# One silu in place of a sigmoid and a product in the expert stage of a decoder layer

### What is the reference?

```python
D_MODEL = 1024
D_EXPERT = 512
N_EXPERTS = 32
TOP_K = 2
MOE_BLOCK = 128
...
    def expert_block(args):
        xblk, ex = args
        hid = jax.nn.silu(xblk @ w_gate[ex]) * (xblk @ w_up[ex])
        return hid @ w_down[ex]
```

### What was edited?

ScalarE applies silu to the gate half in PSUM and writes straight into the hidden buffer, after a wait that the hidden buffer has been read by the transposes of the expert before; VectorE multiplies that by the up half, in place. The sigmoid's own buffer, the first product, its semaphore and the two waits around it go.

```diff
@@ class Kind
-                self.sig = m.sb(f"sig_{f}", [P, 2, FE // 2])
...
-                self.gated = m.sem(f"gated_{f}")
@@ scalar
             def sigmoid(B, e, half):
                 act.wait_ge(B.used, U * e + 4 * half + 4)
                 wait(act, B.hidden, 2 * e - 1 + half)
-                act.activation(B.sig[:, half, :], ps_gu[:, half, 0, :], ACT.Sigmoid).then_inc(B.sigged, 1)
+                wait(act, B.h_turned, 2 * e - 1 + half)
+                act.activation(B.hid[:, half, :], ps_gu[:, half, 0, :], ACT.Silu).then_inc(B.sigged, 1)
@@ vector
             def hidden(B, e, half):
 
                 dve.wait_ge(B.sigged, 2 * e + half + 1)
-                wait(dve, B.h_turned, 2 * e - 1 + half)
-                dve.tensor_tensor(B.hid[:, half, :], B.sig[:, half, :], ps_gu[:, half, 0, :], ALU.mult).then_inc(B.gated, 1)
-                dve.wait_ge(B.gated, 2 * e + half + 1)
                 dve.tensor_tensor(B.hid[:, half, :], B.hid[:, half, :], ps_gu[:, half, 1, :], ALU.mult).then_inc(B.hidden, 1)
...
             def skip_x(e):
-                dve.sem_inc(X.gated, 2)
                 dve.sem_inc(X.hidden, 2)
```

### What did one profiled run look like?

One profiled execution on the slowest core, in us unless ns is written; L12 is line 12 of the kernel. 1 busy time (PEld: TensorE's weight loads), 2 busy tenths in 40 slices (PEclk: granted clock), 3 DMA queues, 4 the chain that ended last, 5 costly groups with the idle time before them and its releaser, 6 DMA issues. The chain is left out here.

```text
span 2850.2 us, 39614 instructions
## 1 busy us (share of the span) xinstructions
PE 2515.5 (88%) x13479; PEld 2149.9 (75%) x13480; DVE 1266.9 (44%) x1733; ACT 1015.4 (36%) x1671; POOL 366.9 (13%) x445
## 2 busy tenths in 40 slices
PE   7999998978999999986999993067998999998997
PEld 7999998976888888864888872046777777776775
DVE  3334442114332522215444442266566656657562
ACT  4321111213332422223222220065565655556552
POOL 1000000001121211000000000412111121112120
PEclk9999999988999999997999995579999999999998
DMA  8877655649555664526444436078778886769672
GB/s 310 301 276 258 233 202 185 249 171 335 189 164 189 207 197 165 196 91 227 158 149 146 152 118 217 6 244 291 231 268 266 278 275 219 268 216 328 222 263 69
DMA packets 232528, 607.82 MB, mean 213 GB/s; under 512 B 34070, under 2 KB 77278, under 8 KB 218294
## 3 DMA queue, kind: packets, MB, share of 16 engines
q1 hardware_dynamic: 194278, 487.23, 48.7%
q0 software_dynamic: 32384, 113.40, 12.8%
q10 hardware_dynamic: 5776, 5.98, 0.6%
HBM read 487.58 MB, written 155.00 MB: 225 GB/s over the span
## 5 line engine op out<-in xcount | busy, mean ns | idle before, releaser
L517 PE MATMUL proj_acc<-proj_w_hi,proj_xs 128*128 128x384 f32 (+1 forms) x2176 | 448.6, 325 | 15.0 <-DMA proj_xs<-xT 12.1
L2057 DVE TENSOR_TENSOR moe_gu_lo<-raw_gu,moe_gu_hi 128x1024 fp32r<-128x1024 f32 x256 | 305.9, 1221 | 217.4 <-ACT moe_gu_hi L1978 216.0
L840 PE MATMUL attn_gate_ps<-attn_w_hi,attn_xs 128*128 128x512 f32 x1088 | 373.0, 415 | 8.9 <-DVE attn_w_lo L957 8.4
L517 PEld LDWEIGHTS proj_acc<-proj_w_hi,proj_xs 128*128 128x128 f32 x2176 | 368.2, 191 | 15.8 <-issue 12.4
L1909 PE MATMUL moe_gu<-moe_gu_hi,moe_xT_m 128*128 128x512 f32 x1024 | 351.1, 415 | 29.8 <-DVEq L2091 17.7
L1978 ACT ACTIVATE moe_gu_hi<-raw_gu 128x1024 fp32r<-128x1024 f32 x256 | 264.1, 1054 | 160.4 <-DMA moe_counts<-counts 73.0
L1909 PEld LDWEIGHTS moe_gu<-moe_gu_hi,moe_xT_m 128*128 128x128 f32 x1024 | 201.8, 197 | 84.6 <-DVE moe_d_lo L2057 23.7
L517 PE MATMUL proj_acc<-proj_w_lo,proj_xs 128*128 128x384 f32 (+1 forms) x1088 | 264.0, 324 | 0.0
L840 PEld LDWEIGHTS attn_gate_ps<-attn_w_hi,attn_xs 128*128 128x128 f32 x1088 | 207.0, 195 | 52.3 <-issue 10.0
L840 PE MATMUL attn_gate_ps<-attn_w_lo,attn_xs 128*128 128x512 f32 x544 | 225.4, 414 | 0.0
L1909 PE MATMUL moe_gu<-moe_gu_lo,moe_xT_m 128*128 128x512 f32 x512 | 209.7, 410 | 0.0
(11 more groups left out here) (262 smaller groups left out, 3833.8 us busy)
## 6 DMA issues: line engine op xcount, KB each, us to landing
raw_gu<-w_gate SPq DMA_DIRECT2D x64, 1024.0 KB, 5.4
raw_gu<-w_up SPq DMA_DIRECT2D x64, 1024.0 KB, 8.0
raw_d<-w_down SPq DMA_DIRECT2D x64, 1024.0 KB, 12.9
proj_xs<-xT SPq DMA_DIRECT2D x51, 1024.0 KB, 5.2
attn_xs<-xT SPq DMA_DIRECT2D x34, 1024.0 KB, 5.0
xT<-proj_xs SPq DMA_DIRECT2D x17, 1024.0 KB, 4.9
proj_w_raw<-w_in POOLq DMA_DIRECT2D x24, 384.0 KB, 7.9
proj_xin<-x SPq DMA_DIRECT2D x17, 512.0 KB, 5.7
```

The lines of the kernel that those rows point to most:

```text
L517: last = pe.matmul(acc[:, q, b, 0:nb], xs[:, q, xp, c, :], w[:, c, b * nb:(b + 1) * nb], start=(c == 0 and i == 0), stop=(c == KC - 1 and ...
L840: last = pe.matmul(ps_gate[:, half, :], xs[:, tile % 2, part, c, :], w[:, half, c, :], start=(i % PER == 0), stop=(i % PER == PER - 1))
L2057: dve.tensor_tensor(lo, raw, hi.bitcast(F32), ALU.subtract).then_inc(w_lo, 1)
```

### What were the times without the change?

| | us |
|---|---|
| time, median of 3 runs | 2842.51 (2841.44 to 2842.92) |
| the profiled execution | 2851.75, span 2850.2 |
| TensorE matmuls busy | 2515.5 (88% of the span) |
| VectorE busy | 1266.9 (44%) |
| ScalarE busy | 1015.4 (36%) |
| sigmoid of a half block, ScalarE, 128x256 | 0.385 each, x64 for M, x30 for X |
| first product (sigmoid times gate), VectorE | 0.42 each, x94 |
| second product (times up), VectorE | 0.42 each, x94 |

### Faster or slower?

Change in run time: -0.58%.

The changed kernel is faster: ratio to the kernel before 0.9942 (95% interval 0.9925 to 0.9958). Of the 2842.5 us before, that is 16.5 us (12 to 21 us). The medians of 20 runs each were 2833.1 us after and 2848.1 us before. Runs of one kernel differ by up to 1%, so the ratio is the number to hold on to. The profiled execution took 2831.41 us (span 2829.9 us), where it took 2851.75 us before.

A forecast was written before the change was run, and what follows sets the result against it. The prediction had TensorE setting the expert stage's pace, except where weights arrive late. Of a 17 x 0.44 = 7.5 us ceiling, two thirds kept gave some 5 us: 2842.5 - 5 = 2837.5 us, range 2832 to 2843 us.

The forecast's parts named there:

- The range: Whole kernel: the time was to lie between 2832 and 2843 us, around a forecast of 2837.5 us.
- The saving per late half: Expert stage, late weights: one product fewer shortens the step from late split to TensorE's transposes by 0.44 us, 17 times.
- A part was lost: Where the next expert also waits for weights, earlier transposes only lengthen that wait; two thirds kept, some 5 us.
- a ceiling: Expert stage: the most the change could win at the 17 late waits, 17 x 0.44 = 7.5 us.
- The X passes: Passes with no splits between: taken as having weights in time, removed products off the path, nothing won.
- The sum: Late experts: 17 x 0.44 = 7.5 us, two thirds kept, some 5 us, taken off 2842.5 us.
- The danger that silu would need a function table: ScalarE's 94 activations: two table switches each, about 200 us, perhaps half showing, some 2940 us; 8% for slower by over 0.2%.
- VectorE's lighter load: Experiments' rival: gain from 94 products of 0.42 us removed anywhere; about 5 us left with 32 removed, ratio 0.998; no chance given.

### Why was the prediction wrong in size and right in direction?

Each expert has an M pass, its first block of rows, and some an X pass ahead of it; each pass has two hidden halves, 0 and 1. The main cause of the measured 16.5 us: VectorE hands hidden half 0 of the M pass to TensorE 0.45 us earlier in the 17 experts whose weights land late, and TensorE's shorter idleness both ends the pass earlier and leaves it less often at half clock. With a throwaway product put back ahead of every hidden half but this one, the ratio to the kernel before was 0.9938 (0.9915 to 0.9961), the whole gain. The size of the two shares comes from the time and mean granted clock of each run. With the changed kernel TensorE was granted half clock for 324.4 us, before for 344.7 us (means of 32 and 82 runs); half of the 20.3 us is 10.1 us. What is left of the time fell from 2681.0 to 2673.7 us, which is 7.3 us. So the clock's share is about 10 of 17 us, if every slow microsecond delays the end. In 12 and 25 runs beside each other on one chip it was less: 12.7 us less at half clock, so 6.4 us, and 5.2 us in what is left.

The traces put the difference into the expert stage. From its first gate and up matmul to TensorE's last, 960.5 us passed before and 940.5 us after (943.9 us in a second profile); of these TensorE had half clock for 47 and 30 us (30 again), and ahead of the stage for 280 and 277 us. Single profiles scatter: in four kernels that hand this half over as late as before or later, the half clock in the stage was 40 to 47 us (mean 45), in six with the half earlier 20 to 44 us (mean 32).

**The range held by luck.** The median after, 2833.1 us, lies between 2832 and 2843 us, but the kernel before took 2848.1 us in the same set of runs and not 2842.5 us. Taken off 2842.5 us, the measured 16.5 us give 2826.0 us, outside the range.

**The saving per late half was right.** The prediction took a saving of 0.44 us for each late half from the distance of the two products; from the late split to the transposes it measured 3.16 us before and 2.71 us after. The number of late halves, 17, was the same in both profiles.

**A part was lost, but at another wait than foretold.** The prediction took 17 x 0.44 = 7.5 us as a ceiling and 5 us as kept, as a longer wait for the next weights would take the rest. ScalarE's wait for the weights did not grow beyond its scatter: 65.4 us before, 63.8 and 66.5 us in two profiles after. TensorE's wait for the gathered rows of the next expert did: 1.4 us before, 8.4 and 6.2 us after, and 4.0 to 8.4 us in all kernels with the earlier half against 0 to 2.5 us in the others. The size of what was kept is not known better than by 1 or 2 us: 7.3 us without the clock's share, less 2.9 us of the X passes, leave 4.4 us; yet with throwaway products that bring the X passes back to their old length, what is left of the time was still 6.0 us below the kernel before. That a transfer takes up shifts was seen: two throwaway products that made the next weights' request 0.67 us later left the ratio at 0.9995.

**The X passes were judged wrongly.** The prediction took their removed products to be off the path. Their hidden half 1 is asked for after only one unit (six matmuls) of the down weights, and TensorE just missed it. The kernel before, one X pass, TensorE:

```profile
2347.90 0.63 PE L1930 MATMUL moe_y_ps<-moe_d_hi,moe_hT_x 128*128 128x512 f32 x2
2348.51 0.44 PE L1918 MATMUL moe_h_ps<-moe_ident,moe_hid_x 128*128 128x128 f32 x2
```

and the kernel after:

```profile
2335.04 0.63 PE L1928 MATMUL moe_y_ps<-moe_d_hi,moe_hT_x 128*128 128x512 f32 x2
2335.51 0.38 PE L1916 MATMUL moe_h_ps<-moe_ident,moe_hid_x 128*128 128x128 f32 x2
```

The transposes stood 0.61 us behind the start of the pair of matmuls before, 0.47 us after, and took 0.44 and 0.38 us. From the pass's first transposes to the M pass it was 9.06 us (2343.94 to 2353.00) and is 8.86 us (2331.07 to 2339.93). All 15 X passes measure like this one, 0.19 us less each in the mean, which is 2.9 us. The waits of TensorE's weight loads in the kernel before had told it; after, this wait is gone:

```profile
PEld moe_h_ps L1918 <- DVE moe_hid_x L2070: 5.8, 14, 0.4
```

**The step that failed most is that a wait was priced at its length.** The sum had no term for the clock, whose share was 6 to 10 us. In the kernel before, 1.88 us of idleness was followed by a granted clock of 0.50, and the last of the 12 matmuls behind it began 4.26 us after the transposes; in the kernel after, the same expert idled 1.14 us, the clock stayed at 1.00 and the last began after 2.84 us. The Trainium skill, TensorE: Matmul & The Clock Gate, section "HAM oscillation — how this bites in real kernels", describes the like: waits for a transfer between bursts of matmuls bring the clock down, and half of the time spent at the lower clock is lost. By that rule 20.3 us less at half clock give back an estimated 10.1 us; the runs agree roughly, as over 34 runs of the kernel before each microsecond at half clock went with 0.63 us of time. With 10 constant transposes put into the wait and both products kept, the time at half clock fell by 13.8 us, which ties it to the idleness; but that kernel's time fell by only 0.13% (not told from zero), so the clock's share is measured through the granted clock and not by a gain in time of its own.

**The rivals.** The danger that silu would need a function table that the copies don't share did not come true: it took 0.380 us in the M passes and 0.384 us in the X passes where the sigmoid took 0.381 and 0.385 us, and ScalarE's busy time went from 1015.4 to 1012.9 us. The Trainium skill, ScalarE: Activation LUTs, section "Table sets: the hidden batching unit", has copy in every set of tables; by that, silu and the copies need no switch, and the trace agrees with its nearly equal busy time. VectorE's lighter load is not the cause either: with throwaway products behind every hidden half but half 0 of M, two thirds of the removed work, the ratio was 0.9924 (0.9898 to 0.9951). With one behind half 0 of M alone it was 0.9952 (0.9932 to 0.9973), which leaves room for a small part of VectorE's earlier splits there.

**What stays open.** With throwaway products behind all hidden halves the ratio was 0.9976, though behind half 0 alone it was 0.9952 and behind the others 0.9924. And with silu, the removed products put back and one more ahead of half 0 of M, the ratio was only 1.0009, where removing one brings 0.994; the interval reaches 1.0031, so a direct cost of 7.6 us is not ruled out, but one of 14 us is. A price for the clock that works for a shorter wait did not show for a longer one.

### What carries over to other kernels?

Where TensorE waits often and shortly, price a shorter wait twice: once by its length, and once by what the granted clock does right behind it, read in the windows that follow the wait. The mean granted clock of some dozen runs beside their times separates the two shares without another profile. Don't read a gain of a few microseconds from the waits of one profile each: for one and the same kernel TensorE's total here was 33.2 and 39.4 us. Before a product is called off the path, look at the waits of the weight loads too, as here they showed a just-missed operand that the matmuls' own waits did not.

### What did the hardware show beyond that?

A product that waits for the one ahead of it costs more than its neighbours that don't. In the timeline of VectorE in a kernel that keeps both products (and has two throwaway ones elsewhere), the first product, the second behind a wait for it, and the split that needs neither:

```profile
2319.90 0.41 DVE L2069 TENSOR_TENSOR moe_hid_m<-moe_sig_m,moe_gu 128x256 f32<-128x256 f32 x1
2320.35 0.42 DVE L2071 TENSOR_TENSOR moe_hid_m<-moe_hid_m,moe_gu 128x256 f32<-128x256 f32 x1
2320.69 2.35 DVE L2058 TENSOR_TENSOR moe_gu_lo<-raw_gu,moe_gu_hi 128x1024 fp32r<-128x1024 f32 x2
```

The second began 0.45 us after the first, the split 0.34 us after the second, though both products took about 0.42 us: without the wait their ends overlap. So the removed product was worth the 0.45 us of a product that is waited for, and not 0.34 us.

Runs of one kernel spread by 1% (2840 to 2871 us for the kernel before on one chip), and most of it goes with the clock: over those 34 runs, the time and the time at half clock have a correlation of 0.88.
